# A hybrid decoder layer on eight cores: the gated-v tiles moved from one part of the input projection into all four, and the last weight loads issued earlier

## The chip, the cores and the metric

One Trainium2 chip, eight cores. Each core runs the same program on two of the sixteen sequences, 4,096 tokens, and the cores do not talk to each other. The time is device microseconds of the slowest core. A core has TensorE (matmuls into eight PSUM banks of 128 x 512 fp32), VectorE, ScalarE (activation functions, each set of which is loaded as a table), GpSimd (POOL) and SyncE (SP); DMAs are issued here from the queues of SP and POOL.

## The reference

One layer, `DEPTH = 1`:

```python
h = rms_norm(x, pre_norm_g[layer]);  proj = h @ w_in[layer]
a_u, a_v, sq, sk, sv, mq, z = jnp.split(proj, split_at, axis=-1)   # 512 512 256 128 128 256 1024
y_a = chunked_spatial_gating(gelu(a_u), gelu(a_v), ...)   # LayerNorm of v in 4 groups of 128, 128x128 mix, times u
y_b = sliding_window_attention(sq, sk, sv, ...)           # window 128, 4 heads, relative bias, sinks
y_c = memory_cross_attention(mq, mk, mv)                  # 256 memory tokens, 4 heads
y = jnp.concatenate([y_a, y_b, y_c], axis=-1) * silu(z)
x = x + rms_norm(y @ w_out[layer], post_norm_g[layer])
```

## The kernel before

A core's tokens are 32 tiles of 128 (`NT = 32`); four tiles are a block (`s`, 0 to 7), so a sequence is four blocks. Stage A of a tile n loads x (`A_ld`, on SP), squares it on ScalarE and takes the power -0.5 on POOL (`A_pr`, into `rrA`), scales it on VectorE (`A_pr2`, into `xs`) and transposes it on TensorE, with the copy to `hT` on VectorE (`A_t`). Stage B of a block is the input projection, in four parts: part 0 gives q, k, memory q and the values of the window attention (`Vaug`), part 1 the four v tiles (gelu into `gv`, LayerNorm, `vhat`) and u (`gu`), part 2 the first half of the gate z (Silu into `sztmp`, multiplied into `gu`), part 3 the second half (`sz47`). Stage C of a tile makes the spatial mix (`g_sp`), the two attentions (`g_pvs`, `g_pvm`) and the transposes of their result; `swa_logits` (exp, times `EBT`) runs for two tiles at a time and `mem_logits` (eight exps into `Em`) for a block at a time. Stage D multiplies by W_out and normalises (`stageD`, `D_fin`).

The LayerNorm of one v tile is four `bn_stats` and four `bn_aggr` on VectorE, two small operations on POOL (`rs4`, the second a power of -0.5), and then what `ln_tail` issues on VectorE: `nm4` and four products into `vhat`. `gv`, `st`, `mv`, `rs4` and `nm4` have two buffers each, `vhat` has eight.

The order of work is written out by hand. Every engine executes its own operations in the order in which the program issues them; `op` only adds waits on semaphores. The main loop runs q from -2 to 33, and one pass is called a slot here. A slot issues, in this order: load and square for tile q + 8; stage C of tile q + 1, interleaved, where q is even, with the window logits of tiles q + 2 and q + 3; the scaling for tile q + 8 after the first of these; `D_fin` of tile q - 2; one part of stage B, `stageB_part((q + 4) // 4, (q + 4) % 4)`; and then a tail of the transposes of A and C and the two halves of `stageD`, interleaved in the slot of part 2 with the memory logits. PSUM banks are handed out in turn (`nb`), so that a matmul group needs the bank of the group eight before it, and waits until ScalarE or VectorE has emptied that one.

Ahead of the loop stands the start. Weights come by POOL's queue, fp32 in DRAM and bf16 on the chip: `load_win_piece(0)` and `(1)` (the columns of part 0), `load_wmem`, then pieces 2 (u) and 3 (v), all issued first. Tiles 0 to 3 go through stage A, then come `mem_pre(0)`, part 0 of block 0, `mem_tr(0)`, `mem_pre(1)`, pieces 4 and 5 (z) and `load_wout`, `mem_kv(0)`, `mem_tr(1)`, `mem_kv(1)` and part 1 of block 0. In what follows a piece is counted from one, so the third is piece 2 (u) and the fourth piece 3 (v).

Of the kernel before, what the change touches and what calls it, by code (L numbers as in the profile page):

```python
# [7 lines left out]
AF = mybir.ActivationFunctionType  # L8
ALU = mybir.AluOpType

P = 128
NT = 32
D = 1024
INW = 2816
EPS = 1e-6
# [138 lines left out]
def build_program():  # L154
    nc = bass.Bass("TRN2", target_bir_lowering=False)
    pg = Prog()
    op = pg.op
# [53 lines left out]
    mhalf, mhalf_b = S("mhalf", [P, 4])  # L211
# [55 lines left out]
    def nb():  # L267
        i = bank_ctr[0] % 8
        bank_ctr[0] += 1
        return banks[i], bank_b[i]  # L270
# [184 lines left out]
    def feat_chunk(s, col, evac):  # L455
        sb = s % 2
        bk, bkb = nb()

        def mm(q):
            r = None  # L460
            for k in range(8):
                r = q.matmul(out=bk[:], lhsT=win_bf[:, k, col:col + P], rhs=hT.t[sb][:, k, :],  # L462
                             start=(k == 0), stop=(k == 7))
            return r
        op("pe", mm, reads=hT_b[sb] + win_bufs(col), excl=[bkb])
        evac(bk, bkb)

    def stageB_part(s, part):
        sb = s % 2
        if part == 0:  # L470
            for c in range(2):
                feat_chunk(s, C_Q + c * P, lambda bk, bkb, c=c: op(
                    "act", lambda q: q.activation(out=qT.t[sb][:, c, :], in_=bk[:], func=AF.Copy),
                    writes=[qT_b[sb][c]], excl=[bkb]))
            feat_chunk(s, C_K, lambda bk, bkb: op(
                "act", lambda q: q.activation(out=kT.t[s % 3][:], in_=bk[:], func=AF.Copy), writes=[kT.b[s % 3]], excl=[bkb]))
            for c in range(2):
                feat_chunk(s, C_MQ + c * P, lambda bk, bkb, c=c: op(
                    "act", lambda q: q.activation(out=mqT.t[sb][:, c, :], in_=bk[:], func=AF.Copy),
                    writes=[mqT_b[sb][c]], excl=[bkb]))  # L480
            bk, bkb = nb()

            def mmsv(q, bk=bk):
                r = None
                for t in range(4):
                    for k in range(8):
                        r = q.matmul(out=bk[:, t * P:(t + 1) * P], lhsT=hT.t[sb][:, k, t * P:(t + 1) * P],  # L487
                                     rhs=win_bf[:, k, C_SV:C_SV + P], start=(k == 0), stop=(k == 7))
                return r
            op("pe", mmsv, reads=hT_b[sb] + win_bufs(C_SV), excl=[bkb])  # L490
            op("act", lambda q, bk=bk: q.activation(
                out=Vaug.t[s % 3][:, :, :, 0:64], in_=bk[:].rearrange("p (t h d) -> p t h d", t=4, h=2), func=AF.Copy),
               writes=[Vaug.b[s % 3]], excl=[bkb])
        elif part == 1:
            def ln_tail(gi, vi):
                op("dve", lambda q: q.scalar_tensor_tensor(out=nm4.t[gi][:], in0=mv.t[gi][:, :, 0], scalar=-1.0,  # L496
                                                           in1=rs4.t[gi][:], op0=ALU.mult, op1=ALU.mult),
                   reads=mv_g[gi] + [rs4.b[gi]], writes=[nm4.b[gi]])
                for g in range(4):
                    op("dve", lambda q, g=g: q.tensor_scalar(  # L500
                        out=vhat.t[vi][:, g * P:(g + 1) * P], in0=gv.t[gi][:, g * P:(g + 1) * P],
                        scalar1=rs4.t[gi][:, g:g + 1], scalar2=nm4.t[gi][:, g:g + 1], op0=ALU.mult, op1=ALU.add),
                       reads=[gv.b[gi], rs4.b[gi], nm4.b[gi]], writes=[vhat_g[vi][g]])

            def u_chunk(c):
                feat_chunk(s, C_U + c * P, lambda bk, bkb: op(
                    "act", lambda q: q.activation(out=gu.t[sb][:, c, :], in_=bk[:], func=AF.Gelu_apprx_tanh),
                    writes=[gu_b[sb][c]], excl=[bkb]))

            pending = None  # L510
            for t in range(4):
                n = s * 4 + t
                gi = n % 2
                vi = n % 8
                bk, bkb = nb()

                def mm(q, t=t, bk=bk):
                    r = None
                    for k in range(8):
                        r = q.matmul(out=bk[:], lhsT=hT.t[sb][:, k, t * P:(t + 1) * P], rhs=win_bf[:, k, C_V:C_V + 512],  # L520
                                     start=(k == 0), stop=(k == 7))
                    return r
                op("pe", mm, reads=[hT_b[sb][t]] + win_bufs(C_V), excl=[bkb])
                op("act", lambda q, bk=bk, gi=gi: q.activation(out=gv.t[gi][:], in_=bk[:], func=AF.Gelu_apprx_tanh),  # L524
                   writes=[gv.b[gi]], excl=[bkb])
                for g in range(4):
                    op("dve", lambda q, g=g, gi=gi: q.bn_stats(out=st.t[gi][:, g, :], in_=gv.t[gi][:, g * P:(g + 1) * P]),  # L527
                       reads=[gv.b[gi]], writes=[st_g[gi][g]])
                for g in range(4):
                    op("dve", lambda q, g=g, gi=gi: q.bn_aggr(out=mv.t[gi][:, g, :], in_=st.t[gi][:, g, :]),  # L530
                       reads=[st_g[gi][g]], writes=[mv_g[gi][g]])
                op("pool", lambda q, gi=gi: q.tensor_scalar(out=rs4.t[gi][:], in0=mv.t[gi][:, :, 1], scalar1=EPS,
                                                            scalar2=None, op0=ALU.add),
                   reads=mv_g[gi], writes=[rs4.b[gi]])
                op("pool", lambda q, gi=gi: q.tensor_tensor(out=rs4.t[gi][:], in0=rs4.t[gi][:], in1=mhalf[:], op=ALU.pow),
                   reads=[rs4.b[gi], mhalf_b], writes=[rs4.b[gi]])
                if pending is not None:
                    ln_tail(*pending)
                pending = (gi, vi)
            u_chunk(0)  # L540
            ln_tail(*pending)
            for c in range(1, 4):
                u_chunk(c)
        elif part == 2:
            for c in range(4):
                def ev(bk, bkb, c=c):
                    zi = c % 2
                    op("act", lambda q: q.activation(out=sztmp.t[zi][:], in_=bk[:], func=AF.Silu),
                       writes=[sztmp.b[zi]], excl=[bkb])
                    op("dve", lambda q: q.tensor_tensor(out=gu.t[sb][:, c, :], in0=gu.t[sb][:, c, :], in1=sztmp.t[zi][:],  # L550
                                                        op=ALU.mult),
                       reads=[sztmp.b[zi], gu_b[sb][c]], writes=[gu_b[sb][c]])
                feat_chunk(s, C_Z + c * P, ev)
        else:
            for c in range(4):
                feat_chunk(s, C_Z + (4 + c) * P, lambda bk, bkb, c=c: op(
                    "act", lambda q: q.activation(out=sz47.t[sb][:, c, :], in_=bk[:], func=AF.Silu),
                    writes=[sz47_b[sb][c]], excl=[bkb]))
# [242 lines left out]
    A_pr2(3)  # L801
    A_t(2)
    A_t(3)
    mem_pre(0)
    setup_rest()
    stageB_part(0, 0)
    mem_tr(0)
    mem_pre(1)
    load_win_piece(4)
    load_win_piece(5)  # L810
    load_wout()
    mem_kv(0)
    A_ld(4)
    mem_tr(1)
# [20 lines left out]
    for q in range(-2, NT + 2):  # L835
        A_ld(q + 9)
        if 0 <= q - 1 < NT:
            D_load(q - 1)
        A_pr(q + 8)
        cg = stageC_rest(q + 1) if 0 <= q + 1 < NT else []  # L840
        sg = []
        mg = []
        if q % 2 == 0 and 0 <= q + 2 < NT:
            sg = swa_logits(q + 2) + swa_logits(q + 3)
            if (q + 2) % 4 == 0:
                mg = mem_logits((q + 2) // 4)
        head = interleave(cg, sg)
        for i, g in enumerate(head):
            g()
            if i == 0:  # L850
                A_pr2(q + 8)
        if not head:
            A_pr2(q + 8)
        if 0 <= q - 2 < NT:
            D_fin(q - 2)
        if 0 <= q + 4 < NT:
            stageB_part((q + 4) // 4, (q + 4) % 4)
        if q == -2:
            setup_compute()
        tail = []  # L860
        if 0 <= q + 8 < NT:
            tail.append(lambda q=q: A_t(q + 8))
        if 0 <= q < NT:
            tail += stageC_tr(q)
        if 0 <= q - 1 < NT:
            tail += stageD(q - 1)
        for g in interleave(mg, tail):
            g()
# [83 lines left out]
```

How the kernel before makes its waits and increments, by code:

```python
        def run(eng_name, e):  # L106
            waited = {}
            for x in by_eng[eng_name]:
                need = {}
                for d in x.deps:
                    di = ins[d]
                    v = counts[di.key] if di.final else di.val
                    if v > need.get(di.key, 0):
                        need[di.key] = v
                for k, v in need.items():
                    if waited.get(k, 0) < v:
                        e.wait_ge(sems[k], v)
                        waited[k] = v
                if x.fn is None:
                    continue
                r = x.fn(e)
                if x.need_inc:
                    r.then_inc(sems[x.key], 16 if x.is_dma else 1)
```

## Time and profile before

| | |
|---|---|
| median of 3 runs | 621.2 us (620.82 to 621.84) |
| the profiled execution | 620.52 us |
| its span, slowest core | 618.6 us (cores 613.9 to 618.6) |
| TensorE matmul busy | 531.7 us, 86% |
| VectorE, ScalarE, POOL busy | 61%, 50%, 26% |
| granted TensorE clock, mean | 0.938 (1 is 2.4 GHz) |

The span runs from the first to the last instruction of the core; the time holds 1.9 us more around it. Busy times overlap between engines, and a share over the whole span is a mean over a start of some 110 us, seven blocks of 62 to 68 us each and an end. PE is TensorE, PEld its weight loads, DVE VectorE, ACT ScalarE.

### The profile page before, as it was taken

How to read it: one execution, taken by the hardware profiler on the slowest of the kernel's cores; microseconds unless marked ns; L12 is line 12 of the kernel's file. 1: busy time of each engine (PE TensorE's matmuls, PEld its weight loads, DVE VectorE, ACT ScalarE, POOL GpSimd, SP SyncE). 2: the span in 40 equal slices, each digit the busy share in tenths (PEclk: the TensorE clock that was granted, in tenths of full speed). 3: DMA queues.
4: the chain of work that ended last, by engine and by line, in shares of the span. 5: the costliest groups of instructions: out<-in, count | busy, mean ns of one | idle time of the engine just before them, and what ended most of it. 6: DMA issues, size and time to landing. Idle time of an engine off the chain costs nothing.

```text
span 618.6 us, 11316 instructions; the slowest of 8 cores (613.9 to 618.6 us)
## 1 busy us (share of the span) xinstructions
PE 531.7 (86%) x3372; PEld 270.1 (44%) x3428; DVE 378.0 (61%) x1010; ACT 309.2 (50%) x558; POOL 160.6 (26%) x284
## 2 busy tenths in 40 slices
PE   0671986999899979998999899998999899998973
PEld 0351533454345434543445435543455444543431
DVE  0512473567565785668475766578566867476493
ACT  2312264545755366536754466526753585347521
POOL 5203220224031321134111412143112412142141
PEclk9995895899899989997999989997999899999997
DMA  8999991220443323440333333430334211111145
GB/s 187 222 187 215 203 166 34 68 69 2 103 104 103 103 59 88 119 120 26 103 103 103 103 103 84 122 104 29 74 112 131 68 69 69 69 69 69 69 171 170
DMA packets 25550, 64.51 MB, mean 104 GB/s; under 512 B 3473, under 2 KB 11793, under 8 KB 25490
## 3 DMA queue, kind: packets, MB, share of 16 engines
q1 hardware_dynamic: 16130, 54.88, 30.2%
q0 software_dynamic: 9360, 8.91, 10.7%
q8 instruction: 28, 0.46, 0.3%
q14 instruction: 32, 0.26, 0.2%
HBM read 55.92 MB, written 16.78 MB: 118 GB/s over the span
## 4 chain that ended last, share of the span: by engine, by line
PE 61%; DVE 10%; issue 9%; DMA 9%; ACT 5%; POOL 3%; SPq 1%; DVEq 0%; ACTq 0%; POOLq 0%
PE bk L462 32%; PE bk L733 13%; PE bk L520 6%; DMA sb_F<-mem 2%; DMA sb_F<-wsT 2%; PE bk L487 2%; DMA sb_F<-ident 2%; DVE sb_F L756 2%; DVE sb_hT L403 2%; PE bk L400 2%; DVE sb_E L590 1%; DVE sb_vhat L500 1%; DMA out<-sb_F 1%; ACT sb_Em L613 1%; PE bk L684 1%
## 5 line engine op out<-in xcount | busy, mean ns | idle before, releaser
L462 PE MATMUL bk<-sb_hT,sb_win_bf 128*128 128x512 bf16 x1062 | 250.8, 394 | 6.1 <-DVE sb_hT L403 2.8
L462 PEld LDWEIGHTS bk<-sb_hT,sb_win_bf 128*128 128x128 bf16 x1088 | 108.0, 101 | 141.3 <-issue 27.0
L733 PE MATMUL bk<-sb_wout_bf,sb_yT 128*128 128x512 bf16 x490 | 114.4, 382 | 13.3 <-ACT sb_Em L613 7.1
L739 DVE TENSOR_TENSOR sb_F<-bk,sb_gpost 128x512 f32<-128x512 f32 x64 | 43.2, 687 | 64.1 <-ACT sb_junk L736 63.5
L733 PEld LDWEIGHTS bk<-sb_wout_bf,sb_yT 128*128 128x128 bf16 x512 | 48.2, 98 | 67.8 <-issue 17.1
L742 POOL TENSOR_SCALAR sb_r<-sb_ss 128x1 f32<-128x1 f32 x32 | 10.9, 342 | 254.8 <-ACT sb_junk L736 254.8
L736 ACT ACTIVATE sb_junk<-bk 128x512 bf16<-128x512 f32 x64 | 38.8, 606 | 59.9 <-PE bk L733 58.5
L390 DVE TENSOR_SCALAR sb_xs<-sb_F,sb_rrA 128x1024 bf16<-128x1024 f32 x36 | 41.2, 1148 | 41.3 <-POOL sb_rrA L383 40.7
L588 ACT ACTIVATE sb_E<-bk 128x512 f32<-128x512 f32 (+1 forms) x64 | 35.6, 582 | 43.1 <-DVE sb_den L668 25.6
L524 ACT ACTIVATE sb_gv<-bk 128x512 f32<-128x512 f32 x32 | 18.4, 596 | 76.1 <-DVE sb_vhat L500 67.9
L520 PE MATMUL bk<-sb_win_bf,sb_hT 128*128 128x512 bf16 x248 | 55.8, 379 | 0.4
L403 DVE TENSOR_TENSOR sb_hT<-bk,sb_gpre 128x1024 bf16<-128x1024 bf16 x32 | 39.0, 1220 | 27.6 <-PE bk L400 27.4
L379 ACT ACTIVATE sb_xs<-sb_F 128x1024 bf16<-128x1024 f32 x36 | 37.9, 1052 | 33.6 <-DMA sb_F<-mem 21.7
L400 PE MATMUL bk<-sb_ident_bf,sb_xs 128*128 128x128 bf16 x288 | 24.4, 237 | 32.6 <-DVE sb_xs L390 32.6
L641 POOL TENSOR_TENSOR sb_yT<-sb_tA,sb_gu 128x512 bf16<-128x512 f32 x32 | 42.8, 1337 | 16.6 <-DVE sb_tA L637 12.8
L756 DVE SCALAR_TENSOR_TENSOR sb_F<-sb_F,sb_r 128x1024 f32<-128x1024 f32 x32 | 40.9, 1277 | 5.6 <-DMA sb_F<-x 5.6
L590 DVE TENSOR_TENSOR sb_E<-sb_E,sb_EBT 128x512 bf16<-128x512 f32 (+1 forms) x64 | 42.8, 690 | 0.8 <-ACT sb_E L588 0.8
L527 DVE BATCH_NORM_STATS2 sb_st<-sb_gv 128x6 f32<-128x128 f32 x128 | 27.9, 280 | 16.8 <-ACT sb_gv L524 16.8
L500 DVE TENSOR_SCALAR sb_vhat<-sb_gv,sb_rs,sb_nm 128x128 bf16<-128x128 f32 x128 | 35.7, 341 | 3.8 <-DVE sb_nm L496 0.5
L520 PEld LDWEIGHTS bk<-sb_win_bf,sb_hT 128*128 128x128 bf16 x256 | 24.6, 98 | 28.3
L400 PEld LDWEIGHTS bk<-sb_ident_bf,sb_xs 128*128 128x128 bf16 x288 | 19.9, 106 | 38.6 <-issue 35.3
L637 DVE SCALAR_TENSOR_TENSOR sb_tA<-bk,sb_vgcol,sb_biasA 128x128 f32<-128x128 f32 x128 | 35.7, 341 | 1.2 <-PE bk L664 1.2
(79 smaller groups left out, 627.0 us busy)
## 6 DMA issues: line engine op xcount, KB each, us to landing
sb_F<-x SPq DMA_DIRECT2D x64, 512.0 KB, 5.4
out<-sb_F SPq DMA_DIRECT2D x32, 512.0 KB, 3.8
sb_win_bf<-win POOLq DMA_DIRECT2D x4, 1024.0 KB, 34.6
sb_F<-mem SPq DMA_DIRECT2D x4, 512.0 KB, 11.4
sb_wout_bf<-wout POOLq DMA_DIRECT2D x2, 1024.0 KB, 32.9
sb_win_bf<-win POOLq DMA_DIRECT2D x1, 1280.0 KB, 19.7
sb_wmem_bf<-wmem POOLq DMA_DIRECT2D x1, 1024.0 KB, 35.1
sb_EBT<-ebias SPq DMA_DIRECT2D x1, 512.0 KB, 13.7
```

The source lines that it names most:

```text
L390: op("dve", lambda q: q.tensor_scalar(out=xs.t[j][:], in0=ft[:], scalar1=rrA.t[j][:, 0:1], scalar2=None, op0=ALU.mult), reads=[fb, rrA.b[j ...
L400: r = q.transpose(out=bkv[:, k, :], in_=xs.t[j][:, k * P:(k + 1) * P], identity=ident_bf[:])
L403: op("dve", lambda q: q.tensor_tensor(out=dst_t[:, :, dst_col:dst_col + P], in0=bkv, in1=gam[:].unsqueeze(2).to_broadcast([P, 8, P]), op=A ...
L462: r = q.matmul(out=bk[:], lhsT=win_bf[:, k, col:col + P], rhs=hT.t[sb][:, k, :], start=(k == 0), stop=(k == 7))
L500: op("dve", lambda q, g=g: q.tensor_scalar(out=vhat.t[vi][:, g * P:(g + 1) * P], in0=gv.t[gi][:, g * P:(g + 1) * P], scalar1=rs4.t[gi][:, ...
L520: r = q.matmul(out=bk[:], lhsT=hT.t[sb][:, k, t * P:(t + 1) * P], rhs=win_bf[:, k, C_V:C_V + 512], start=(k == 0), stop=(k == 7))
L590: op("dve", lambda q: q.tensor_tensor(out=E.t[ei][:, c0:512], in0=E0.t[e0i][:, c0:512], in1=EBT[:, kv * 512 + c0:(kv + 1) * 512], op=ALU.m ...
L641: op("pool", lambda q: q.tensor_tensor(out=yT.t[yi][:, 0:4, :], in0=tA.t[ci][:].rearrange("p (g c) -> p g c", g=4), in1=gu.t[sb][:, :, t * ...
L733: r = q.matmul(out=bk[:], lhsT=yT.t[yi][:, k, :], rhs=wout_bf[:, k, hs], start=(k == 0), stop=(k == 7))
L736: op("act", lambda q: q.activation(out=junk[:], in_=bk[:], func=AF.Square, accum_out=ss2.t[di][:, half:half + 1]), writes=[ss2_b[di][half] ...
L739: op("dve", lambda q: q.tensor_tensor(out=tOt[:, hs], in0=bk[:], in1=gpost[:, hs], op=ALU.mult), reads=[gpost_b], writes=[tO_b[half]], exc ...
L756: op("dve", lambda q: q.scalar_tensor_tensor(out=ft[:], in0=tOt[:], scalar=r2.t[di][:, 0:1], in1=ft[:], op0=ALU.mult, op1=ALU.add), reads= ...
```

## The change

Part 1 loses its loop over four v tiles. A new function `v_tile(s, t)` does one tile, and every call of `stageB_part(s, part)` begins with `ln_tail()` for the tile before and `v_tile(s, part)`; what is still open is held in `ln_pending`. After the last part the loop calls `ln_tail()` once more. At the start, pieces 4 and 5 and `load_wout` are issued ahead of `mem_pre(0)`.

```diff
+    ln_pending = [None]
+
+    def ln_tail():
+        if ln_pending[0] is None:
+            return
+        gi, vi = ln_pending[0]
+        ln_pending[0] = None
...
+    def v_tile(s, t):
...
+        op("pe", mm, reads=[hT_b[sb][t]] + win_bufs(C_V), excl=[bkb])
+        op("act", lambda q: q.activation(out=gv.t[gi][:], in_=bk[:], func=AF.Gelu_apprx_tanh),
+           writes=[gv.b[gi]], excl=[bkb])
...
+        ln_pending[0] = (gi, vi)
+
     def stageB_part(s, part):
         sb = s % 2
+        ln_tail()
+        v_tile(s, part)
         if part == 0:
...
         elif part == 1:
...
-            pending = None
-            for t in range(4):
...
-                if pending is not None:
-                    ln_tail(*pending)
-                pending = (gi, vi)
-            u_chunk(0)
-            ln_tail(*pending)
-            for c in range(1, 4):
-                u_chunk(c)
+            for c in range(4):
+                feat_chunk(s, C_U + c * P, lambda bk, bkb, c=c: op(
...
     A_t(3)
+    load_win_piece(4)
+    load_win_piece(5)
+    load_wout()
     mem_pre(0)
...
     mem_pre(1)
-    load_win_piece(4)
-    load_win_piece(5)
-    load_wout()
     mem_kv(0)
...
             stageB_part((q + 4) // 4, (q + 4) % 4)
+        elif q + 4 == NT:
+            ln_tail()
```

The parts of `ln_tail` and `v_tile` that are left out issue the same operations, on the same shapes, as part 1 did.

## Rows read from the trace of the kernel before

**Rows 1.** Windows, blocks 1 to 6: busy us by engine, clock, DMA, GB/s.
```profile
119.90:182.75 62.85, 59.64 (x395) 30.09 (x401) 42.16 (x120) 35.91 (x65) 15.89 (x27) 0.97 0.25 61
...
sum 401.17, PE 378.85 PEld 189.39 DVE 271.89 ACT 223.96 POOL 107.22; mean PE 63.14 PEld 31.57 DVE 45.31 ACT 37.33 POOL 17.87
```

**Rows 2.** Windows: part 2 of block 1; parts 1 and 2 of block 3; part 3 of block 2; part 0 of block 3.
```profile
151.65:169.50 17.85, 15.13 (x86) 6.70 (x87) 10.70 (x21) 13.23 (x22) 2.13 (x4) 0.90 0.36 89
265.00:287.74 22.74, 20.71 (x124) 9.99 (x123) 17.77 (x69) 11.46 (x22) 10.17 (x19) 0.96 0.28 77
287.74:305.00 17.26, 15.92 (x87) 7.01 (x90) 10.19 (x22) 11.29 (x21) 2.07 (x1) 0.85 0.32 93
236.88:249.96 13.08, 12.87 (x88) 6.53 (x88) 9.01 (x19) 7.36 (x16) 3.83 (x8) 1.00 0.38 91
249.96:265.00 15.04, 14.99 (x119) 8.56 (x120) 9.16 (x17) 7.64 (x14) 2.11 (x4) 1.00 0.43 122
```

**Rows 3.** Waits: who waited for whom, us in total, times, longest.
```profile
ACT sb_gv L524 <- DVE sb_vhat L500: 67.9, 15, 7.5
```

**Rows 4.** Timeline of DVE, block 3, part 1: start us, us, line, operation.
```profile
272.08 0.86 DVE L527 BATCH_NORM_STATS2 sb_st<-sb_gv 128x6 f32<-128x128 f32 x4
...
273.14 0.87 DVE L527 BATCH_NORM_STATS2 sb_st<-sb_gv 128x6 f32<-128x128 f32 x4
...
275.20 1.12 DVE L500 TENSOR_SCALAR sb_vhat<-sb_gv,sb_rs,sb_nm 128x128 bf16<-128x128 f32 x4
```

**Rows 5.** Timeline of ACT, block 1, part 2.
```profile
157.42 1.28 ACT L548 ACT_TABLE_LOAD   x1
158.72 1.09 ACT L548 ACTIVATE sb_sztmp<-bk 128x512 bf16<-128x512 f32 x2
160.16 1.09 ACT L548 ACTIVATE sb_sztmp<-bk 128x512 bf16<-128x512 f32 x2 [0.36 <-DVE sb_gu L550]
...
162.56 3.04 ACT L613 ACTIVATE sb_Em<-bk 128x512 bf16<-128x512 f32 x6
```

**Rows 6.** Timeline of DVE, block 1, part 2.
```profile
158.46 1.28 DVE L756 SCALAR_TENSOR_TENSOR sb_F<-sb_F,sb_r 128x1024 f32<-128x1024 f32 x1
159.65 0.76 DVE L550 TENSOR_TENSOR sb_gu<-sb_gu,sb_sztmp 128x512 bf16<-128x512 bf16 x2
```

**Rows 7.** Timeline of PE, block 1, part 2: the first matmuls of stageD.
```profile
163.68 3.12 PE L733 MATMUL bk<-sb_wout_bf,sb_yT 128*128 128x512 bf16 x7 [1.92 <-ACT sb_Em L613]
```

**Rows 8.** Chain of waits, block 2, part 1: start us, us, what.
```profile
204.85 6.91 PE bk L462 x32
211.76 0.45 PE bk L400 x8
```

**Rows 9.** Timeline of POOL at the start: the DMA instructions of weight pieces.
```profile
4.45 1.78 POOL L339 DMA_DIRECT2D sb_win_bf<-win  x2
...
57.88 2.29 POOL L339 DMA_DIRECT2D sb_win_bf<-win  x2
```

**Rows 10.** DMA issues, 5.4 to 5.9 us: KB, us from issue to landing.
```profile
sb_win_bf<-win POOLq DMA_DIRECT2D x1, 1024.0 KB, 54.3
```

**Rows 11.** DMA issues, 4.4 to 5.2 us.
```profile
sb_win_bf<-win POOLq DMA_DIRECT2D x1, 1024.0 KB, 44.5
```

**Rows 12.** Windows: part 0 of block 0.
```profile
24.80:38.00 13.20, 13.15 (x75) 6.48 (x77) 1.51 (x2) 4.82 (x9) 1.48 (x4) 1.00 1.07 198
```

**Rows 13.** Timeline of PE at the start.
```profile
41.12 1.91 PE L435 MATMUL bk<-sb_hT,sb_wmem_bf 128*128 128x256 bf16 x16 [2.27 <-DVE sb_hT L403]
...
81.96 1.06 PE L400 MATMUL bk<-sb_ident_bf,sb_xs 128*128 128x128 bf16 x16
...
83.38 3.63 PE L462 MATMUL bk<-sb_hT,sb_win_bf 128*128 128x512 bf16 x15
...
96.40 0.77 PE L317 MATMUL bk<-sb_F 128*128 128x128 f32 x2 [4.59 <-DVE sb_F L309]
...
109.13 8.27 PE L462 MATMUL bk<-sb_hT,sb_win_bf 128*128 128x512 bf16 x31 [0.22 <-issue]
```

More of the change, by code:

```diff
@@ L466, in feat_chunk, with mm @@
         evac(bk, bkb)
+    ln_pending = [None]
[4 more added lines that the diff above has]
+        ln_pending[0] = None
+        op("dve", lambda q: q.scalar_tensor_tensor(out=nm4.t[gi][:], in0=mv.t[gi][:, :, 0], scalar=-1.0,
+                                                   in1=rs4.t[gi][:], op0=ALU.mult, op1=ALU.mult),
+           reads=mv_g[gi] + [rs4.b[gi]], writes=[nm4.b[gi]])
+        for g in range(4):
+            op("dve", lambda q, g=g: q.tensor_scalar(
+                out=vhat.t[vi][:, g * P:(g + 1) * P], in0=gv.t[gi][:, g * P:(g + 1) * P],
+                scalar1=rs4.t[gi][:, g:g + 1], scalar2=nm4.t[gi][:, g:g + 1], op0=ALU.mult, op1=ALU.add),
+               reads=[gv.b[gi], rs4.b[gi], nm4.b[gi]], writes=[vhat_g[vi][g]])
+    def v_tile(s, t):
+        sb = s % 2
+        n = s * 4 + t
+        gi = n % 2
+        vi = n % 8
+        bk, bkb = nb()
+        def mm(q):
+            r = None
+            for k in range(8):
+                r = q.matmul(out=bk[:], lhsT=hT.t[sb][:, k, t * P:(t + 1) * P], rhs=win_bf[:, k, C_V:C_V + 512],
+                             start=(k == 0), stop=(k == 7))
+            return r
+        op("pe", mm, reads=[hT_b[sb][t]] + win_bufs(C_V), excl=[bkb])
+        op("act", lambda q: q.activation(out=gv.t[gi][:], in_=bk[:], func=AF.Gelu_apprx_tanh),
+           writes=[gv.b[gi]], excl=[bkb])
+        for g in range(4):
+            op("dve", lambda q, g=g: q.bn_stats(out=st.t[gi][:, g, :], in_=gv.t[gi][:, g * P:(g + 1) * P]),
+               reads=[gv.b[gi]], writes=[st_g[gi][g]])
+        for g in range(4):
+            op("dve", lambda q, g=g: q.bn_aggr(out=mv.t[gi][:, g, :], in_=st.t[gi][:, g, :]),
+               reads=[st_g[gi][g]], writes=[mv_g[gi][g]])
+        op("pool", lambda q: q.tensor_scalar(out=rs4.t[gi][:], in0=mv.t[gi][:, :, 1], scalar1=EPS, scalar2=None,
+                                             op0=ALU.add),
+           reads=mv_g[gi], writes=[rs4.b[gi]])
+        op("pool", lambda q: q.tensor_tensor(out=rs4.t[gi][:], in0=rs4.t[gi][:], in1=mhalf[:], op=ALU.pow),
+           reads=[rs4.b[gi], mhalf_b], writes=[rs4.b[gi]])
+        ln_pending[0] = (gi, vi)
     def stageB_part(s, part):
         sb = s % 2
+        ln_tail()
+        v_tile(s, part)
         if part == 0:
@@ L494, in stageB_part @@
         elif part == 1:
[L495 to L503, printed above, removed]
@@ L505, in u_chunk @@
-            def u_chunk(c):
-                feat_chunk(s, C_U + c * P, lambda bk, bkb: op(
+            for c in range(4):
+                feat_chunk(s, C_U + c * P, lambda bk, bkb, c=c: op(
                     "act", lambda q: q.activation(out=gu.t[sb][:, c, :], in_=bk[:], func=AF.Gelu_apprx_tanh),
                     writes=[gu_b[sb][c]], excl=[bkb]))
-            pending = None
-            for t in range(4):
[L512 to L536, printed above, removed]
-                if pending is not None:
-                    ln_tail(*pending)
-                pending = (gi, vi)
```

## The prediction

> **What bounds the kernel now.** I read the page first, then the stretches of the six full blocks (four tiles each, a block lasting from its part 0 to the next block's part 0), then the chain of waits inside one block, then the timelines of the engines there, and last the start with its DMAs.
>
> In the six blocks TensorE is busy 378.85 of 401.17 us [rows 1]: it is the bound, and a block loses time only where TensorE stands still or runs at half clock. Cut into its four slots, block 3 shows where [rows 2]: the slots of part 3 (13.08 us, from 236.88) and part 0 (15.04 us) are full and at clock 1.00. The slot of part 1 has 2.03 us idle in 22.74 at clock 0.96, the slot of part 2 1.34 us idle in 17.26 at 0.85. A clock mean m over a stretch t costs about (1 - m)t: 0.9 and 2.6 us.
>
> Part 1's loss is the LayerNorm chain. Four gelus come in a row with two gv buffers, and the third waits for VectorE to finish vhat of the first: 67.9 us of such waits [rows 3]. VectorE needs about 1.1 us for statistics and aggregates of one tile, then 1.1 us for vhat plus some 0.2 for nm4 [rows 4]; four tiles and the waits push its queue back until TensorE, needing the banks that VectorE empties, stops.
>
> Part 2's loss is of another kind. Block 1 shows it alone: its VectorE reaches that slot without arrears, and the slot still takes 17.85 us at clock 0.90 [rows 2]. There the queue of ScalarE is the limit: exps of the window logits, a table load, four Silus of which the third waits for the product on VectorE that frees sztmp, another table load, then the exps of the memory logits [rows 5, 6]. stageD's first matmul needs the bank that the first of these exps empties, and starts at 163.68, 12.03 us after the slot began at 151.65 [rows 2, 7]. Unhindered it would come after 32 wide matmuls of 0.216 us (6.9), six memory logits (1.3) and the transposes of A (0.45) and of C (half that), so after 8.9 us [rows 8].
>
> **The change in the steady blocks.** The arithmetic is the same; each slot gets one v tile: 8 matmuls (8 x 0.216 = 1.73 us on TensorE), one gelu, one set of statistics, and the tail of the tile before. So, counted from block 3:
>
> - Part 0: 15.04 + 1.73 = 16.8 us. TensorE keeps its banks: the v gelu ends about 7.7 us into the slot (exps until 5.7, load 1.28, gelu 0.6), and the transposes of C that need its bank come after 12.
> - Part 3: 13.08 + 1.73 = 14.8 us. Gelu and Silu now stand in one slot with a table load each, but there is no exp in it, so ScalarE has room.
> - Part 1: three v tiles leave (24 x 0.216 = 5.2 us) and the loss of 2.0 + 0.9 goes: 22.74 - 5.2 - 2.9 = 14.6 us. The gv wait has gone, since a buffer is reused two slots later.
> - Part 2: here the work moved lands in the slot that is already late. Behind the last exp (about 157.4 on block 1's clock) come, new, a table load and a gelu, 1.28 + 0.6, until 159.3, and a second load and two Silus until 161.7. VectorE has D_fin until 159.7 [rows 6], then the moved tail (1.3) and the statistics (1.1), until 162.1, and only then the first product with sztmp (0.4), which the third Silu waits for: it starts at 162.6 instead of 160.16. Two Silus and the load of exp follow (by the same 2.4 us the exp moves from 162.56 to 165.0), and stageD starts 1.1 us behind that, as now, at 166.1, 14.5 us into the slot; TensorE, with 1.73 us more to do, gets there at 10.6. The wait grows from 3.1 to 3.9 us, the slot to 17.85 + 1.73 + 0.7 = 20.3 us.
>
> Sum 16.8 + 14.6 + 20.3 + 14.8 = 66.5 us. Before, blocks 2 to 6 average (401.17 - 62.85) / 5 = 67.7 us [rows 1]. So 1.2 us less a block, if the clock falls for as long as in block 1 (0.10 of 17.85 us, or 1.8 us lost); if it stays low as long as in block 3 (2.6 + 0.9 lost) the block takes 68.2, 0.5 more. Block 1 itself lacked most of part 1's loss and gains nothing (+0.7 to +2.4), and block 7, without stage A, up to 1. Together -6 to +5; I take -2.5, nearer to block 1, whose wait is the same kind. What was VectorE's stall in part 1 is thus mostly paid back as ScalarE's and VectorE's joint lateness in part 2.
>
> On table loads: a switch here costs 1.28 us, and the first Silu starts 0.02 us after its load ends [rows 5]. The Trainium skill (ScalarE: Activation LUTs, "What ACT_TABLE_LOAD costs") prices a switch at about 2.66 us, a drain of 1.38 us included, and tells authors to do all of one table set before switching. By that figure the added switch in part 2 would cost some 1.4 us more in each of six blocks, or 8 us in the sum; the row shows no such gap, so the sum is made without it.
>
> **The change at the start.** This decides. Part 0 of block 0 now begins with a v tile, and TensorE works in order. The v columns are the fourth win piece, issued on POOL's queue second in the pair at 4.45, so at 5.3 [rows 9], and landing 54.3 us later [rows 10]: 59.6. The third piece, issued at 4.45, lands 44.5 us later [rows 11], at 49.0, so the pieces of this queue come one behind the other, 10.6 us apart. Before, part 0 needed only the first two pieces and ran from 24.8 to 38.0 [rows 12]. Now the whole part, and everything queued behind it on TensorE (mem_tr, mem_kv, mem_tr, mem_kv, part 1), waits for that piece; the gelu holds ScalarE's queue and the statistics VectorE's. x tile 5 is also issued later, since its buffer frees later, which leaves the piece more bandwidth at the end: I take 59.0.
>
> From there, step by step: v tile and part 0, 1.7 + 13.2 [rows 12], to 73.9. mem_tr(0) and mem_kv(0): before from 38.0 to two runs of 16 matmuls after 41.12, that is 44.9 [rows 13], 6.9 us, to 80.8. mem_tr(1) and mem_kv(1), whose data have long landed: transposes 0.9, the 2.3 us wait for hT and 3.8 of matmuls [rows 13], to 87.8. Part 1, now 40 matmuls at 0.216, to 96.4. Transposes and window logits 1.4 (81.96 to 83.38 [rows 13]), to 97.8. Part 2 up to the bias matmuls, 13.0 before (83.38 to 96.40), now with load, gelu, tail and statistics ahead of the products as above, some 1.7 more: to 112.5. To part 3, 12.7 (96.40 to 109.13), to 125.2. Part 3 to part 0 of block 1, 10.77 before (109.13 to the start of block 1 in rows 1) and 1.7 for the v tile, to 137.7. Before it was 119.90: **17.8 us later**. Bounds: 12 if the piece lands some 4 us earlier and the clock recovers at once between the pieces, 21 if the clock falls in the new pauses.
>
> The hoist of pieces 4, 5 and wout should give nothing: before, they were issued from 57.88 [rows 9], just as the fourth piece was landing. They queue behind the v piece on the same queue, and 10.6 us later is long before 97.8, when part 2 now wants the next one; without the hoist they would have waited on POOL behind rs4 of the v tile, so it only avoids a loss. The four DMA instructions take about 1 us each [rows 9] from POOL at 20, when mem_pre(0), needed on TensorE only after 59, has 30 us of cover; without that cover they would cost their 4 us.
>
> The tail after the last part is the same apart from one ln_tail on VectorE, under 1.5 us and hidden behind part 3 of block 7.
>
> **Sum.** Profiled execution: span 618.6, time 620.52, so 1.9 us around it; its time is 0.7 below the median 621.2. Span 618.6 + 17.8 - 2.5 = 633.9, plus 1.9 is 635.8: I forecast **636 us**.
>
> **Rivals.**
> 1. *As forecast*, late start, level blocks: 636, own range 625 to 647 (start 12 to 21, blocks -6 to +5, each end widened by 1). Chance 0.73.
> 2. *Faster*: part 2's lateness was arrears after all, and with part 1's chain gone stageD never waits. Then part 2 takes its bare TensorE work, 8.9 + 3.5 of stageD (16 x 0.216) + 1.0 of the last logits and of C, plus 1.73, so 15.1, and the block 61.3: 6.4 less in five blocks, and 5.0 in block 1 (62.85 against 61.3 - 3.5, since it has one stageD less), 37 in all, against 17.8: 601. It decides from 3.0 us gained a block, a part 2 slot under 18.5 us; between that and the full gain lie 601 to 620. For it: in block 3 the slot's own idle time is only 1.34. Against: block 1 had no arrears and waited longest. Chance 0.13.
> 3. *The piece comes early* and the start costs 0 to 5 us (the queues share differently when x tile 5 is absent): 618 to 624. Against: the pieces before it land in turn [rows 10, 11], and nothing else on their queue moves. Chance 0.07.
> 4. *The hoisted pieces share with the v piece* instead of following it: one to three more pieces at 10.6 us each before it is complete, 647 to 668. Against: the third and fourth came in turn [rows 10, 11]. Chance 0.04.
> 5. *Each added switch holds ScalarE for twice its load*, a gap as long as the load behind it: 1.28 us more in part 2 of six blocks, 7.7 in all, 644. Against: no gap behind the loads now [rows 5]. Chance 0.03. This is the rule of the Trainium skill named above.
>
> Beyond 0.2%, or 1.2 us (about what a measurement of this kernel can tell from no change), the same cases give: faster 0.14 (rival 2 and a seventh of rival 3), same 0.04 (most of the rest of rival 3), slower 0.82. The range that leaves 2 in 10 out is 623 to 647; nearly all of the faster case lies under it.
>
> **What the profile would show.** Right: TensorE idle from about 24 to 59 us, then a v matmul first; part 0 of block 1 near 138; the gv wait on vhat gone; two more table loads in each block (none more would mean that gelu and Silu share a set); part 1's slot 14.6 us without idle time; in part 2 stageD waiting for Em by 3 to 4 us, with the clock falling there. Wrong: the v matmul starting well before 55, or part 2 slots under 18.5 us.

## The result and the profile after

The changed kernel takes 646.73 us (median of 8 runs, 645.61 to 647.46), the kernel before, timed beside it, 621.61 us: ratio 1.0403, 95% interval 1.0391 to 1.0415, or 25 us more; the forecast was 636. Its profiled execution took 648.28 us with a span of 646.6 us on the slowest core, 28.0 more than before. That splits into three stretches: to the start of part 0 of block 1 143.62 us (119.90 before, +23.7), from there through the six full blocks 402.77 us (401.17 before, +1.6), and the rest 100.2 us (97.6 before, +2.7). The profiled pair thus differs by 3 us more than the timed medians do.

The page of the changed kernel, busy time first, then TensorE's busy tenths in 40 slices of the span:
```profile
PE 537.9 (83%) x3428; PEld 268.4 (42%) x3428; DVE 380.6 (59%) x1010; ACT 334.2 (52%) x574; POOL 154.7 (24%) x284
...
PE   0200979699989997999899998999899989998973
```
TensorE has about the same work as before and a longer span. Slices three and four, some 16 us each, are empty. The timeline of TensorE shows what it waits for (start, us, line, operation, idle time before and what ended it), with the DMA issue of that piece below it (count, KB, us from issue to landing):
```profile
64.24 3.57 PE L494 MATMUL bk<-sb_win_bf,sb_hT 128*128 128x512 bf16 x8 [40.21 <-DMA sb_win_bf<-win]
67.60 9.49 PE L462 MATMUL bk<-sb_hT,sb_win_bf 128*128 128x512 bf16 x40
...
94.06 1.89 PE L494 MATMUL bk<-sb_win_bf,sb_hT 128*128 128x512 bf16 x8
...
143.62 1.90 PE L494 MATMUL bk<-sb_win_bf,sb_hT 128*128 128x512 bf16 x8
```
```profile
sb_win_bf<-win POOLq DMA_DIRECT2D x1, 1024.0 KB, 58.8
```
L494 is the matmul of a v tile, L462 that of the other columns. Part 0 of block 0, at 24.80 before [rows 12], now begins with a v tile at 64.24, when the fourth piece has landed: issued at 5.3, 58.8 us under way. On the other cores that first v matmul starts at 60.2 to 62.3. From it to block 1 the kernel needs 79.4 us (forecast 78.7).

Windows of the changed kernel (busy us of PE, PEld, DVE, ACT, POOL with counts, then clock, DMA share, GB/s): blocks 1, 2 and 6, then the slots of parts 1, 2 and 3 of block 1 and of part 0 of block 2. They answer to [rows 1, 2].
```profile
143.62:208.25 64.63, 61.77 (x402) 30.24 (x401) 41.88 (x121) 39.10 (x66) 16.27 (x27) 0.95 0.21 66
208.25:276.81 68.56, 64.97 (x419) 31.70 (x417) 46.52 (x126) 40.88 (x70) 17.06 (x33) 0.95 0.27 93
478.54:546.39 67.85, 65.00 (x418) 31.75 (x416) 46.41 (x126) 40.86 (x69) 17.07 (x33) 0.95 0.23 78
```
```profile
157.16:171.90 14.74, 14.74 (x102) 7.30 (x99) 9.19 (x31) 5.92 (x13) 4.24 (x7) 1.00 0.01 1
171.90:193.51 21.61, 18.75 (x99) 7.79 (x97) 13.08 (x35) 15.29 (x25) 3.60 (x7) 0.84 0.24 74
193.51:208.25 14.74, 14.74 (x102) 7.26 (x99) 10.95 (x31) 9.19 (x17) 4.97 (x10) 1.00 0.34 108
208.25:225.24 16.99, 16.99 (x130) 9.42 (x129) 11.58 (x31) 9.73 (x16) 3.55 (x7) 1.00 0.28 94
```
Three slots are full and at clock 1.00. Part 1's is among them; before, in block 3, it lost 2.03 us of idle time and some clock [rows 2], and there too it is now full, with 14.74 us. All of a block's loss is now in part 2: 21.61 us, 2.86 of them idle, at a mean clock of 0.84 (part 2 of the other full blocks takes 19.7 to 22.1 us). Blocks 2 to 6 average 67.6 us as against 67.7 before; the gain of one slot is paid back in another.

Why part 2 is late is seen on ScalarE and VectorE there (timelines of block 1, as in [rows 5, 6]), with TensorE's matmul of `stageD` (L735) last:
```profile
178.02 1.28 ACT L498 ACT_TABLE_LOAD   x1
179.32 0.60 ACT L498 ACTIVATE sb_gv<-bk 128x512 f32<-128x512 f32 x1
179.93 1.28 ACT L550 ACT_TABLE_LOAD   x1
181.23 1.09 ACT L550 ACTIVATE sb_sztmp<-bk 128x512 bf16<-128x512 f32 x2
183.02 1.08 ACT L550 ACTIVATE sb_sztmp<-bk 128x512 bf16<-128x512 f32 x2 [0.70 <-DVE sb_gu L552]
184.12 1.28 ACT L615 ACT_TABLE_LOAD   x1
185.42 3.04 ACT L615 ACTIVATE sb_Em<-bk 128x512 bf16<-128x512 f32 x6
```
```profile
178.95 1.28 DVE L758 SCALAR_TENSOR_TENSOR sb_F<-sb_F,sb_r 128x1024 f32<-128x1024 f32 x1
180.41 1.11 DVE L479 TENSOR_SCALAR sb_vhat<-sb_gv,sb_rs,sb_nm 128x128 bf16<-128x128 f32 x4
181.44 0.86 DVE L501 BATCH_NORM_STATS2 sb_st<-sb_gv 128x6 f32<-128x128 f32 x4
182.50 0.76 DVE L552 TENSOR_TENSOR sb_gu<-sb_gu,sb_sztmp 128x512 bf16<-128x512 bf16 x2
```
```profile
186.26 3.57 PE L735 MATMUL bk<-sb_wout_bf,sb_yT 128*128 128x512 bf16 x8 [1.64 <-ACT sb_Em L615]
```
On VectorE the tail (vhat) and the statistics of v now stand between `D_fin` (L758) and the first product with `sztmp` (L552). The first two Silus are done at 182.3; the third needs the `sztmp` buffer that this product frees, and waits 0.70 us for it. The exps into `Em` come after a further load, and `stageD` waits for the bank that the first of them empties. It starts 14.36 us into the slot, 12.03 before [rows 2, 7], at half clock: eight matmuls in 3.57 us.

### The profile page after: what moved, and what is told of

Same layout as the page of the kernel before. It is cut to its first block, busy times and chain, and to the rows that moved or that the text cites. A ratio compares the mean times of both kernels' runs of the same rounds, so it can differ in the third digit from the quotient of the medians.

```text
span 646.6 us, 11323 instructions; the slowest of 8 cores (641.7 to 646.6 us)
## 1 busy us (share of the span) xinstructions
PE 537.9 (83%) x3428; PEld 268.4 (42%) x3428; DVE 380.6 (59%) x1010; ACT 334.2 (52%) x574; POOL 154.7 (24%) x284
## 4 chain that ended last, share of the span: by engine, by line
PE 66%; DVE 10%; issue 7%; another core or an unknown queue 6%; ACT 4%; DMA 4%; POOL 2%; SPq 0%; DVEq 0%; ACTq 0%; POOLq 0%
PE bk L462 28%; PE bk L735 17%; PE bk L494 7%; DVE sb_E L592 3%; PE bk L534 2%; DMA sb_F<-ident 2%; PE bk L400 2%; DVE sb_F L758 2%; DMA out<-sb_F 1%; ACT L615 1%; PE bk L686 1%; DVE sb_vhat L479 1%; PE bk L582 1%; PE bk L634 1%
## 5 line engine op out<-in xcount | busy, mean ns | idle before, releaser
L462 PE MATMUL bk<-sb_hT,sb_win_bf 128*128 128x512 bf16 x1088 | 240.9, 380 | 1.0 <-DVE sb_hT L403 1.0
L462 PEld LDWEIGHTS bk<-sb_hT,sb_win_bf 128*128 128x128 bf16 x1088 | 106.5, 98 | 130.6 <-issue 3.2
L735 PE MATMUL bk<-sb_wout_bf,sb_yT 128*128 128x512 bf16 x512 | 130.9, 412 | 15.1 <-ACT sb_Em L615 10.6
L494 PE MATMUL bk<-sb_win_bf,sb_hT 128*128 128x512 bf16 x256 | 63.5, 393 | 40.3 <-DMA sb_win_bf<-win 40.2
L735 PEld LDWEIGHTS bk<-sb_wout_bf,sb_yT 128*128 128x128 bf16 x512 | 50.9, 104 | 80.7 <-issue 36.2
L506 POOL TENSOR_SCALAR sb_rs<-sb_mv 128x4 f32<-128x4 f32 x32 | 7.9, 247 | 243.9 <-DVE sb_mv L504 243.9
L390 DVE TENSOR_SCALAR sb_xs<-sb_F,sb_rrA 128x1024 bf16<-128x1024 f32 x36 | 44.0, 1225 | 30.1 <-POOL sb_rrA L383 29.9
L494 PEld LDWEIGHTS bk<-sb_win_bf,sb_hT 128*128 128x128 bf16 x256 | 23.3, 100 | 68.4 <-issue 47.1
L592 DVE TENSOR_TENSOR sb_E<-sb_E,sb_EBT 128x512 bf16<-128x512 f32 (+1 forms) x64 | 44.1, 709 | 0.9 <-ACT sb_E L590 0.8
L758 DVE SCALAR_TENSOR_TENSOR sb_F<-sb_F,sb_r 128x1024 f32<-128x1024 f32 x32 | 40.9, 1277 | 5.9 <-DMA sb_F<-x 5.6
L643 POOL TENSOR_TENSOR sb_yT<-sb_tA,sb_gu 128x512 bf16<-128x512 f32 x32 | 38.3, 1196 | 6.0 <-DVE sb_den L670 4.1
L544 ACT ACTIVATE sb_gu<-bk 128x512 bf16<-128x512 f32 x32 | 19.1, 597 | 35.8 <-PE bk L462 35.8
```

The lines of the kernel that those rows point to most:

```text
L390: op("dve", lambda q: q.tensor_scalar(out=xs.t[j][:], in0=ft[:], scalar1=rrA.t[j][:, 0:1], scalar2=None, op0=ALU.mult), reads=[fb, rrA.b[j ...
L592: op("dve", lambda q: q.tensor_tensor(out=E.t[ei][:, c0:512], in0=E0.t[e0i][:, c0:512], in1=EBT[:, kv * 512 + c0:(kv + 1) * 512], op=ALU.m ...
L643: op("pool", lambda q: q.tensor_tensor(out=yT.t[yi][:, 0:4, :], in0=tA.t[ci][:].rearrange("p (g c) -> p g c", g=4), in1=gu.t[sb][:, :, t * ...
L735: r = q.matmul(out=bk[:], lhsT=yT.t[yi][:, k, :], rhs=wout_bf[:, k, hs], start=(k == 0), stop=(k == 7))
L758: op("dve", lambda q: q.scalar_tensor_tensor(out=ft[:], in0=tOt[:], scalar=r2.t[di][:, 0:1], in1=ft[:], op0=ALU.mult, op1=ALU.add), reads= ...
```

## The experiments

Every kernel was timed beside the kernel before on the same chip; ratios are to that, so the changed kernel stands at 1.0403. "Blocks" is the sum of the six full blocks in the profiled execution (before 401.17, changed 402.77). Unless it says otherwise a diff is against the changed kernel.

**1. No v tile in part 0 of block 0.** Its tiles 0 and 1 stand in part 1, as early as the piece was wanted before.
```diff
-        v_tile(s, part)
+        tiles = [part]
+        if s == 0:
+            tiles = [[], [0, 1], [2], [3]][part]
+        if not tiles:
+            ln_tail()
+        for t in tiles:
+            ln_tail()
+            v_tile(s, t)
```


> The changed kernel, but in block 0 alone part 0 has no v tile and part 1 has v tiles 0 and 1; everything else, the hoist included, stays. My theory (the late start comes from part 0 waiting for the v piece of the weights, and the steady blocks are level): TensorE starts part 0 near 25 us again, the start gives back 20 to 24 us, and the time is 625 us, within 622 to 628. Rival A (the hoisted loads take bandwidth from the transfers that the start needs): the start stays some 4 to 10 us late, 629 to 635. Rival B (the spread costs time in the steady blocks): 640 or more.

623.38 us, ratio 1.0055 (1.0036 to 1.0074), blocks 400.57. TensorE starts part 0 at 25.32, and part 1 at 68.35, where it began before too (68.36). One block of eight, put another way, gives back 22 of the 25 us.

**2. The hoist alone**, on the kernel before; the same three lines go from behind `mem_pre(1)`:
```diff
     A_t(3)
+    load_win_piece(4)
+    load_win_piece(5)
+    load_wout()
     mem_pre(0)
```


> The kernel before with only the hoist: weight pieces 4 and 5 and the output weights are issued ahead of mem_pre(0). My theory (they queue behind the v piece, which lands near 60 us in any case): 621 us, within 619.5 to 623; the v piece lands 53 to 56 us after its issue, as before. Rival A (the hoisted loads share the DMA engines with the pieces in front of them and with the memory tiles): the v piece lands 2 to 5 us later, the memory tiles of the second sequence too, and the time is 624 to 628. A third way (a load that was late before is now on time): 615 to 618.

619.88 us, ratio 1.0002 (0.9981 to 1.0022): nothing.

**3. The change without the hoist** (those three lines back behind `mem_pre(1)`).

> The changed kernel without the hoist: pieces 4 and 5 and the output weights are issued after mem_pre(1), on POOL behind the first rs4 and thus after the v piece has landed. My theory: the v piece lands at the same time, the late pieces are issued near 80 us and still come just in time for part 2 of block 0 near 104 us: 646 us, within 643 to 649. Rival A (the hoist delays the v piece): the v piece lands 2 to 4 us earlier and the time falls to 642 to 644. Rival C (the hoist is needed): part 2 of block 0 waits for piece 4, 650 to 660.

644.57 us, ratio 1.0396 (1.0378 to 1.0413). TensorE's first v matmul starts at 60.44 on the slowest core:
```profile
60.44 3.57 PE L494 MATMUL bk<-sb_win_bf,sb_hT 128*128 128x512 bf16 x8 [36.80 <-DMA sb_win_bf<-win]
```
The intervals overlap, so the time tells no difference. The landings do not settle it either. Over the eight cores the fourth piece takes 52.0 to 55.0 us here and 54.8 to 58.8 in the changed kernel, with the hoist; but it takes 53.6 to 55.8 in the kernel before and 52.9 to 55.6 in experiment 2, where the same hoist did not move it. That transfers issued behind the piece slow it is not shown.

**4. The v piece ahead of memory weights and u** in the loads at the start.
```diff
     load_win_piece(1)
+    load_win_piece(3)
     load_wmem()
     load_win_piece(2)
-    load_win_piece(3)
```


> The changed kernel with the v piece issued third on POOL's queue, ahead of the memory weights and of the u piece, which move back by one. My theory (the start waits for this piece alone, and the pieces land one behind the other about 10 us apart): it lands near 41 us instead of 61, part 0 starts there, and the time falls by about 18 to 20 us to 627, within 623 to 632. Rival A (the pieces share the engines instead of following one another): the v piece still lands after 50 us, and the time stays above 636.

623.98 us, ratio 1.0056 (1.0037 to 1.0074). Part 0 starts 14.5 us later than in the kernel before, and block 1 does not:
```profile
39.32 3.57 PE L494 MATMUL bk<-sb_win_bf,sb_hT 128*128 128x512 bf16 x8 [15.81 <-DMA sb_win_bf<-win]
42.69 10.08 PE L462 MATMUL bk<-sb_hT,sb_win_bf 128*128 128x512 bf16 x40
...
62.87 1.06 PE L400 MATMUL bk<-sb_ident_bf,sb_xs 128*128 128x128 bf16 x16
...
69.65 1.89 PE L494 MATMUL bk<-sb_win_bf,sb_hT 128*128 128x512 bf16 x8
```
The kernel before stood idle for 12.15 us in front of the transposes of `mem_tr(1)`, whose input was ready only at 56.92:
```profile
56.92 1.01 PE L400 MATMUL bk<-sb_ident_bf,sb_xs 128*128 128x128 bf16 x8 [12.15 <-DVE sb_xs L390]
```
So the start has some 13 us of slack, and part 1 comes at 69.65 instead of 68.36. Experiments 1 and 4 keep the v tiles of blocks 1 to 7 where the change put them and agree within 0.1%: the cause at the start is the wait for the landing of one piece.

The rest starts from experiment 1, to see the blocks by themselves.

**5. No v tile in part 2**: two in part 1, the tail of the second behind the second u chunk.
```diff
+        tiles = [[0], [1, 2], [], [3]][part]
+        if s == 0:
+            tiles = [[], [0, 1, 2], [], [3]][part]
...
+                if c == 1:
+                    ln_tail()
```


> The kernel of e1 (start mended) with no v tile in part 2: part 0 has tile 0, part 1 tiles 1 and 2, whose last tail follows the second u chunk, part 3 tile 3 (block 0: tiles 0 to 2 in part 1). My theory (the blocks came out level because the moved tile and tail make ScalarE's and VectorE's queues later in the very slot that is already late): part 2's slot falls from 21.6 to about 17.9 us, the block from 67.6 to 66, and the time from 623.4 to 613, within 610 to 618. Rival D (the slot is late for its exps alone, and the v tile there costs only its matmuls): 621 to 625.

625.35 us, ratio 1.0082 (1.0063 to 1.0102), blocks 403.75: missed. The waits and two timeline lines of block 3 show why:
```profile
ACT sb_gv L498 <- DVE sb_vhat L479: 33.8, 6, 6.1
PE bk L692 <- DVE sb_hT L403: 11.8, 5, 2.5
```
```profile
278.89 0.60 ACT L498 ACTIVATE sb_gv<-bk 128x512 f32<-128x512 f32 x1 [6.03 <-DVE sb_vhat L479]
281.51 0.16 DVE L475 SCALAR_TENSOR_TENSOR sb_nm<-sb_mv,sb_rs 128x4 f32<-128x4 f32 x1 [1.70 <-POOL sb_rs L509]
```
Two tiles in one part rebuild half of the old chain: the second gelu waits 6.03 us for the vhat that frees its buffer, and VectorE waits in `ln_tail` for POOL's `rs4`, with the copies to `hT` queued behind it. Part 1 of that block takes 19.56 us, 17.37 of them busy, and part 2, with no v tile of its own, still 17.06 at clock 0.85. The forecast of 17.9 us for part 2 held, so the miss is part 1. Block 1 shows part 2 alone: its part 1 is full (16.47 us at clock 1.00), and its part 2 takes 18.18.

**6. Four sztmp buffers**, so that no Silu of part 2 waits for a product.
```diff
-    sztmp = Ring(nc, "sztmp", [P, 512], BF16, 2)
+    sztmp = Ring(nc, "sztmp", [P, 512], BF16, 4)
...
-                    zi = c % 2
+                    zi = c % 4
```


> The kernel of e1 with four sztmp buffers instead of two, so that the third Silu of part 2 no longer waits for VectorE's product. My theory (that wait, 0.7 us in the changed kernel, stands on the chain to stageD): the exps of the memory logits start 0.7 us earlier, and over seven blocks the time falls by 4 to 6 us to 618.5, within 616 to 621. Rival E (only ScalarE's own work and table loads count): 622 to 625.

612.76 us, ratio 0.9879 (0.9863 to 0.9894), blocks 390.97. The direction was as expected, the gain of 10.6 us about twice the forecast. Block 3, ScalarE, then TensorE, then the slot of part 2 as a window:
```profile
291.60 2.06 ACT L556 ACTIVATE sb_sztmp<-bk 128x512 bf16<-128x512 f32 x4
```
```profile
295.83 3.51 PE L741 MATMUL bk<-sb_wout_bf,sb_yT 128*128 128x512 bf16 x8 [1.64 <-ACT sb_Em L621]
```
```profile
282.29:302.04 19.75, 17.71 (x99) 7.61 (x97) 12.90 (x35) 15.18 (x24) 3.87 (x7) 0.91 0.31 81
```
The four Silus run in one go, and `stageD` starts 13.54 us into the slot. The same slot in experiment 1:
```profile
283.99:305.19 21.20, 18.55 (x98) 7.69 (x97) 13.08 (x35) 15.29 (x24) 3.58 (x7) 0.84 0.27 76
```
Of the 1.45 us between the two slots, 0.6 is idle time of PE (2.04 as against 2.65) and 0.84 is busy time: the same matmuls at clock 0.91 instead of 0.84. So in this block the wait itself was the smaller part of what it cost, and in some blocks the clock did not fall at all (last section).

**7. One table load less in part 2**: its v tile uses Silu in place of gelu, so what that tile computes is another function.
```diff
-        op("act", lambda q: q.activation(out=gv.t[gi][:], in_=bk[:], func=AF.Gelu_apprx_tanh),
+        op("act", lambda q: q.activation(out=gv.t[gi][:], in_=bk[:], func=(AF.Silu if t == 2 else AF.Gelu_apprx_tanh)),
```


> The kernel of e1 in which the v tile of part 2 (one of four) uses Silu where the reference has gelu, so that part 2 has one table load less; this changes the result and serves only the time. My theory (in part 2 the chain runs through D_fin, the moved tail and the statistics on VectorE to the third Silu, whatever ScalarE does before): the third Silu starts at the same place of the slot, and the time stays at 623, within 621 to 624.5. Rival E (the added table load is the price): 1.28 us in each of seven blocks, 613 to 616.

624.79 us, ratio 1.0078 (1.0061 to 1.0094): no gain. The wait that stands behind the load took the time over (waits of this kernel; experiment 1 has 5.1 us in 6 waits there):
```profile
ACT sb_sztmp L556 <- DVE sb_gu L558: 14.1, 7, 2.6
```
In block 3 the third Silu waits 2.13 us instead of 0.71, and `stageD` starts 14.35 us into the slot, as in experiment 1 (14.36).

**8. Experiments 5 and 6 together.**

> e5 and e6 together: no v tile in part 2 and four sztmp buffers. My theory: with the tail and the statistics gone from part 2 the third Silu waits only 0.4 us, so this adds 2 to 3 us to the gain of e5: 610.5, within 607 to 616. If e5 gains nothing: 619 to 622.

624.96 us (median of three runs), ratio 1.0071 (1.0051 to 1.0091): missed, for the reason of 5; ScalarE's wait on vhat is there again, 34.1 us in 6 waits.

**9. The v tile of part 2 at the end of part 1**, behind the four u chunks, where nearly a slot lies between it and the tile before; its tail follows in part 3.
```diff
+        tiles = [[0], [1], [], [3]][part]
+        if s == 0:
+            tiles = [[], [0, 1], [], [3]][part]
...
+            ln_tail()
+            v_tile(s, 2)
```


> The kernel of e1 with part 2's v tile issued at the end of part 1, behind the four u chunks and behind the tail of tile 1, so that no VectorE operation waits for POOL's rs4 right behind it as in e5; part 2 is free of LayerNorm work and has one table load less. My theory (the moved tile and tail are what makes part 2 later than its own matmuls account for): stageD starts 12.0 us into the slot instead of 14.4, the slot takes 17.9 us, the block 65.9 instead of 67.6, the time is 615, within 612 to 618. Rival D (the slot's lateness is its own, and the tile costs there about what it costs elsewhere): the wait of stageD stays near 3 us, the clock still falls, 621 to 625.

615.69 us, ratio 0.9931 (0.9908 to 0.9954), blocks 394.66. ScalarE and TensorE in part 2 of block 3, and the windows of parts 1 and 2:
```profile
293.01 1.08 ACT L556 ACTIVATE sb_sztmp<-bk 128x512 bf16<-128x512 f32 x2 [0.30 <-DVE sb_gu L558]
```
```profile
296.25 3.38 PE L741 MATMUL bk<-sb_wout_bf,sb_yT 128*128 128x512 bf16 x8 [1.64 <-ACT sb_Em L621]
```
```profile
267.76:284.26 16.50, 16.50 (x110) 8.11 (x107) 13.02 (x43) 7.29 (x17) 6.28 (x12) 1.00 0.28 97
284.26:302.33 18.07, 15.68 (x90) 6.84 (x89) 10.86 (x22) 13.39 (x22) 2.28 (x5) 0.91 0.27 88
```
Part 1 holds two v tiles, as in experiment 5, and is full all the same, at clock 1.00: 16.50 us, where experiment 5 took 19.56. In part 2 the third Silu waits 0.30 us and `stageD` starts 11.99 us into the slot.

**10. Experiment 9 with four sztmp buffers.**

> e9 with four sztmp buffers. My theory: the third Silu waits for nothing, stageD starts some 0.4 us earlier than in e9, and the clock stays up in some blocks as in e6: 610, within 606 to 614. Rival D: as e6, 612 to 615. If it is the length of TensorE's pause that decides over the clock, and the pause is no shorter than e6's 2.9 us: no better than e6.

610.17 us, ratio 0.9841 (0.9824 to 0.9859), blocks 391.05, `stageD` 11.58 us into the slot of block 3. The blocks figure is that of the slowest core, and no less than experiment 6's (390.97); the median of the eight cores is 387.8, as against 390.8 there. This is the best version: 1.6% under the kernel before.

**11. Experiment 10 without the hoist.**

> e10 without the hoist of pieces 4 and 5 and the output weights. My theory (the hoist neither helps nor hurts where part 0 does not wait for the v piece): as e10 within 1.5 us. Rival A (the hoisted loads slow the transfers that the start needs): 2 to 4 us faster than e10.

609.03 us, ratio 0.9848 (0.9788 to 0.9908). One of the four runs took 616.40 us, so the interval is wide; no difference from experiment 10 can be told.

## Why the prediction was right in kind and short in size

The kernel became slower by the forecast mechanism. Of the 12.7 us by which the span was forecast too low (633.9 against 646.6), 5.9 are in the start, 4.1 in the blocks and 2.7 in the end. All three err the same way. The median of 646.73 lies only 0.3 us inside the range of rival 1 (625 to 647), and the profiled execution (648.28) outside it, so that the range held is in part luck.

**The start: right, and the term mis-sized was the landing of the v piece.** It was taken to land at 59.0, after subtracting a little for an x tile issued later; it was usable at 64.24 on the slowest core and at 60.2 to 62.3 on the others. That is 5.2 of the 5.9 us; the chain from there (part 0, mem_tr, mem_kv, parts 1 to 3) took 79.4 us as against 78.7. The start's +23.7 us lies above the forecast's bound of 21; the medians of the eight cores, 119.3 before and 141.1 after, give +21.8. Each core now waits for its own piece, and the slowest core is the one where it was longest under way (58.8 us, 54.8 to 56.8 on the others), while the forecast read the landing on one core (54.3). The idea that the v piece would have more bandwidth is not borne out: no core of the changed kernel had it in less than 54.8 us. Whether the hoist is part of the lateness stays open, since experiment 3 speaks for it and experiment 2 against (landings under experiment 3). Rival 4 (sharing), at 10.6 us for each hoisted piece, is out, and so is rival 3, an early piece. Experiments 1 and 4 show the cause at the start by two different edits; 1 removes the wait for the piece, 4 shortens it to 15.81 us and hides that in the old idle time before the memory tiles.

**The blocks: each mechanism right, the sum 4.1 us off.** Part 1 came out at 14.74 us (14.6), part 0 at 16.99 (16.8), part 3 at 14.74 (14.8), and the wait of gv for vhat is gone. `stageD` in part 2 started 14.36 us into the slot (14.5). But the slot took 21.61 us as against 20.3: the clock, taken to stay low for as long as before (0.90), had a mean of 0.84. By (1 - m)t that is 3.5 instead of 1.8 us. Blocks 2 to 6 thus landed, with 67.6 us, inside the bounds of 66.5 to 68.2, nearer to their upper end, and block 1 (+1.8) inside its own. Rival 2, no lateness in part 2, would have shown a slot of about 15 us, and is out.

**Part 2's chain: shown, with one reading narrowed.** The forecast named the load, the gelu, the tail and the statistics together. Experiment 6 shows that the wait of the third Silu for the product on VectorE stands on the way to `stageD`, since its removal alone lets `stageD` start 0.8 us sooner in block 3 and brings the blocks from 400.6 to 391.0. Experiment 7 shows that the table load costs nothing while that wait is there: the Silus came earlier and waited longer. Experiment 9 shows the other side: with gelu, load and statistics moved out of part 2 and the ring unchanged, `stageD` starts 2.4 us sooner (11.99 against 14.36) and the blocks take 394.7.

Rival 5, a gap as long as the load at each switch, is out: the load at 179.93 takes 1.28 us, the gelu ahead of it ends 0.01 us before it starts, and the Silu starts at 181.23, 0.02 us behind its end. The rule of the Trainium skill (ScalarE: Activation LUTs, "What ACT_TABLE_LOAD costs") is a switch of about 2.66 us with a drain of 1.38 us; the changed kernel's trace agrees with the load and shows no drain. The count of loads is as forecast: 64 instead of 48, two more a block.

**The hoist: right that it gives nothing** to the time, with or without the change (experiments 2 and 3; experiment 11 cannot tell).

**The end cost 2.7 us.** The forecast had block 7 gain up to 1 us and put the rest at nothing. Parts 0 to 2 of block 7 take 48.8 us from part 0's start to part 3's, as before (48.9), and from there to the end 51.5 us as against 48.6. A v tile of 1.73 us now stands in part 3, where there was none; parts 0 to 2 have one tile less and take as long, since part 2 lasts 17.9 us instead of 14.9. The other 1 us was not taken apart. Experiment 1 has the same kind of end (99.6 us from block 7 on, 97.6 before); that is 2.0 of the 2.2 us by which its span is longer.

## What to carry to other kernels

Before work is moved ahead in an in-order queue, look for the first pass: what it needs may not have arrived, and everything behind it waits, while the steady state shows nothing; here one tile in one block of eight cost 22 of 25 us. Work spread evenly is not placed well by that: the slot that already had the joint limit of two engines took its share badly, and the same tile at the end of the slot before (experiment 9) cost less. Where two engines hand a small ring of buffers back and forth, count the ring before the instructions: two more buffers were worth more than a table load.

## What the hardware showed that was not expected

**The clock in part 2 makes up much of the price of a short wait in some blocks, and none of it in others.** The granted clock fell from 2.4 to 1.2 GHz while TensorE waited for the exps of part 2, and half-clock matmuls follow (eight in 3.57 us, where eight of the same size take 1.89 at clock 1.00). In experiment 6 the same work gave blocks with and without that fall (windows of blocks 2, 4 and 6):
```profile
182.89:250.55 67.66, 65.34 (x418) 31.83 (x417) 46.47 (x126) 40.77 (x70) 17.37 (x33) 0.95 0.34 95
316.78:380.57 63.79, 61.77 (x413) 31.10 (x411) 45.71 (x126) 40.24 (x70) 17.37 (x33) 1.00 0.36 100
446.64:511.09 64.45, 62.57 (x419) 31.36 (x417) 46.35 (x126) 40.64 (x69) 17.38 (x33) 1.00 0.28 84
```
That is 3.2 to 3.9 us between a block at clock 0.95 and one at 1.00. Not all of it is the clock: `stageD` comes 13.8 us into the slot of part 2 in block 2, 12.5 in block 4 and 13.4 in block 6. In experiment 10, `stageD` comes 0.4 us earlier into the slot than in experiment 9, but the slot's clock in block 3 was 0.82 as against 0.91. Nor does the idle time of the slot alone decide. Part 2 of block 7 in the changed kernel has 2.98 us of it, in two pauses of 1.19 and 1.79 us, more than block 1's 2.86, and stays at clock 1.00:
```profile
577.23:595.17 17.94, 14.96 (x91) 6.65 (x90) 12.71 (x37) 14.33 (x25) 3.73 (x8) 1.00 0.17 60
```
What decides between the two stays open.

**The weight pieces of one queue landed in turn.** On the slowest core of the changed kernel the third to sixth pieces, issued at 4.4, 5.3, 21.4 and 22.4, landed at 54.1, 64.1, 71.0 and 77.4. That agrees with the reading of the kernel before [rows 10, 11]; how the transfers share the time until then was not tested.
